# Expert products in groups of 32 places, four side by side, with overflow weights copied into slabs by VectorE, ScalarE and GpSimd

**Profile.** One profiled execution on the slowest core, in us unless ns is written; L12 is line 12 of the kernel. 1 busy time (PEld: TensorE's weight loads), 2 busy tenths in 40 slices (PEclk: granted clock), 3 DMA queues, 4 the chain that ended last, 5 costly groups with the idle time before them and its releaser, 6 DMA issues.

```text
span 1683.3 us, 31825 instructions
## 1 busy us (share of the span) xinstructions
PE 1626.1 (97%) x13603; PEld 1359.5 (81%) x13603; DVE 752.2 (45%) x1199; ACT 649.3 (39%) x1312; POOL 388.4 (23%) x348
## 2 busy tenths in 40 slices
PE   9999989999999999999999999978999999999998
PEld 8999867998899999999877898765666666666665
DVE  6875676653466656877566473261000000000111
ACT  5445576544455455445566563431100010000001
POOL 4992443310100002995334220010100000000000
PEclk9999999999999999999999999998999999999999
DMA  8544366656844646455355665732588888878773
GB/s 351 184 175 172 128 193 214 251 201 225 325 153 152 213 135 250 151 200 179 126 180 178 244 225 181 303 158 92 184 294 285 294 293 286 291 284 285 265 252 124
DMA packets 61855, 365.21 MB, mean 217 GB/s; under 512 B 7060, under 2 KB 11732, under 8 KB 24340
## 3 DMA queue, kind: packets, MB, share of 16 engines
q1 hardware_dynamic: 59524, 355.91, 59.6%
q0 software_dynamic: 2192, 7.28, 1.3%
HBM read 338.68 MB, written 24.48 MB: 216 GB/s over the span
## 4 chain that ended last, share of the span: by engine, by line
PE 87%; DVE 6%; ACT 3%; DMA 3%; issue 1%; POOL 0%; SPq 0%; ACTq 0%; DVEq 0%
PE ps L1254 27%; PE ps L620 14%; PE ps L621 14%; PE ps L622 14%; DVE wL L316 2%; PE ps L1239 1%; PE ps L1295 1%; PE ps L917 1%; PE ps L1031 1%; PE ps L1256 1%; PE ps L1057 1%; PE ps L870 1%; PE ps L1274 1%; PE ps L894 1%; DMA ring<-w_o_dram 1%
## 5 line engine op out<-in xcount | busy, mean ns | idle before, releaser
L316 DVE TENSOR_TENSOR wL<-ring,wH 128x1024 fp32r<-128x1024 f32 x284 | 362.2, 1281 | 259.5 <-ACT wH L310 256.8
L620 PE MATMUL ps<-hH,wH 128*128 128x264 f32 x1344 | 383.7, 286 | 3.0 <-DVE hL L1825 2.6
L621 PE MATMUL ps<-hL,wH 128*128 128x264 f32 x1344 | 380.8, 283 | 0.0
L622 PE MATMUL ps<-hH,wL 128*128 128x264 f32 x1344 | 380.5, 283 | 0.0
L310 ACT ACTIVATE wH<-ring 128x1024 fp32r<-128x1024 f32 x284 | 297.6, 1054 | 87.3 <-PE ps L622 86.1
L1254 PE MATMUL ps<-ring,xg_all 128*64 x1408 | 314.7, 384 | 5.9 <-ACT xg_all L1754 5.9
L1256 PE MATMUL ps<-ring,xg_all 128*64 128x256 f32 x1408 | 314.7, 384 | 0.0
L1254 PEld LDWEIGHTS ps<-ring,xg_all 128*64 128x64 f32 x1408 | 192.5, 138 | 112.4 <-issue 12.2
L620 PEld LDWEIGHTS ps<-hH,wH 128*128 128x128 f32 x1344 | 253.1, 188 | 7.8 <-issue 4.0
L621 PEld LDWEIGHTS ps<-hL,wH 128*128 128x128 f32 x1344 | 253.2, 188 | 0.1
L622 PEld LDWEIGHTS ps<-hH,wL 128*128 128x128 f32 x1344 | 252.0, 187 | 0.0
(11 more groups left out here) (393 smaller groups left out, 2198.6 us busy)
## 6 DMA issues: line engine op xcount, KB each, us to landing
ring<-x_gu_dram SPq DMA_DIRECT2D x88, 1024.0 KB, 4.8
ring<-w_in_dram SPq DMA_DIRECT2D x56, 1024.0 KB, 4.8
ring<-x_down_dram SPq DMA_DIRECT2D x44, 1024.0 KB, 4.8
ring<-w_gu_dram SPq DMA_DIRECT2D x22, 1024.0 KB, 4.9
stream<-states_dram SPq DMA_DIRECT2D x32, 512.0 KB, 4.3
ring<-w_out_dram SPq DMA_DIRECT2D x16, 1024.0 KB, 4.9
o_states_dram<-stream SPq DMA_DIRECT2D x32, 512.0 KB, 5.1
ring<-kc_dram SPq DMA_DIRECT2D x12, 1024.0 KB, 4.8
```

Of the source, the lines that this page charges most:

```text
L316: dve.tensor_tensor(wL[:, buf * PIECE:buf * PIECE + n], slot(s, half * n, n), f32(wH[:, buf * PIECE:buf * PIECE + n]), ALU.subtract).then_ ...
L620: pe.matmul(dst, wh, high(k0 + k), start=k0 + k == 0, stop=False)
L621: pe.matmul(dst, wh, low(k0 + k), start=False, stop=False)
L622: ins = pe.matmul(dst, wl, high(k0 + k), start=False, stop=k0 + k == k_all - 1)
```

**Timings so far.**

| what | value |
|---|---|
| median of 3 runs (lowest, highest) | 1679.52 us (1673.9, 1685.83) |
| profiled execution, its own time / its span | 1685.05 us / 1683.3 us |
| busy share of the span: PE, DVE, ACT, POOL | 97%, 45%, 39%, 23% |
| mean granted clock of TensorE | 0.987 |
| chain that ended last: PE / its line 1254 | 87% / 27% |
| 128x256 expert products, line 1254 and line 1256, records | 2112 and 2112 |
| expert weight loads, each landing a median 4.8 us after issue | 88 + 44 of 1024 KB |

**Computes.**

```python
def moe_swiglu(h, w_router, w_gate, w_up, w_down):
    logits = jnp.einsum('bld,de->ble', h, w_router).astype(jnp.float32)
    top_val, top_idx = lax.top_k(logits, TOP_K)
    gate = jax.nn.softmax(top_val, axis=-1)
    combine = jnp.einsum('blk,blke->ble', gate, jax.nn.one_hot(top_idx, N_EXPERTS, ...))
    out = jnp.zeros_like(h)
    for e in range(N_EXPERTS):
        act = jax.nn.silu(h @ w_gate[e]) * (h @ w_up[e])
        out = out + combine[..., e:e + 1] * (act @ w_down[e])
    return out
```

**Change tried.** Units become 32 places: eight own units and sixteen overflow units, 768 places in six quads. A quad is four products of 32 places side by side. The first product of a quad takes its weights from the block by a register, as before; own units take theirs at a fixed place; the other ten overflow units take theirs from a slab, a 128x256 copy out of the block that VectorE (four a block), ScalarE (four) or GpSimd (two) makes, again with the place in a register. Slabs are double buffered: the copies of block n wait for its landing and for the end of block n - 2. The ring gains two slots, in the `stream` buffer. Half a gather is 384 places instead of 512, the transposes of a chunk six instead of eight, a scatter six units instead of eight. The diff, cut to its core:

```diff
-UNIT, OVER, PAIRS = P // 2, NE, NE
-PLACES = PAIRS * P
+UNIT, OVER, QUADS = P // 4, 2 * NE, 6
+PLACES, HALF = QUADS * P, QUADS * P // 2
+DVE_SPREAD, ACT_SPREAD, POOL_SPREAD = (12, 9, 7, 14), (6, 13, 10, 8), (11, 15)
+SPREAD_BY_QUAD = {2: (1, 0, 0), 3: (2, 2, 0), 4: (4, 3, 0), 5: (4, 4, 2)}
+MOE_SLOTS = 6
...
+                    for n in range(MOE_BLOCKS):
+                        s, home, at = moe_slot(n, first)
...
+                            sp.wait_ge(block_done, n - MOE_SLOTS + 1)
...
-                def unit_products(g0, lower, upper, first, last):
+                def quad_products(n, g0, stationary, first, last):
...
-                        pe.matmul(group_bank(g, lo, 256, UNIT), lower(u), ring[:, bass.ds(expert_of[u] * 256 + s * BLOCK, 256)],
-                                  start=fresh, stop=last, skip_group_check=True)
-                        ins = pe.matmul(group_bank(g, lo, 256, UNIT, UNIT), upper(u), ring[:, s * BLOCK + u * 256:s * BLOCK + (u + 1) * 256],
-                                        start=fresh, stop=last, skip_group_check=True)
+                        if g in SPREAD_BY_QUAD:
+                            by_dve, by_act, by_pool = SPREAD_BY_QUAD[g]
+                            pe.wait_ge(spread_dve, SPREAD_DVE0 + len(DVE_SPREAD) * n + by_dve)
+                            if by_act:
+                                pe.wait_ge(spread_act, SPREAD_ACT0 + len(ACT_SPREAD) * n + by_act)
+                            if by_pool:
+                                pe.wait_ge(spread_pool, SPREAD_POOL0 + len(POOL_SPREAD) * n + by_pool)
+                        for j in range(4):
+                            kind, u = unit_at(g, j)
+                            if j == 0:
+                                moving = home[:, bass.ds(expert_of[u] * 256 + at, 256)]
+                            elif kind == "own":
+                                moving = home[:, at + u * 256:at + (u + 1) * 256]
+                            else:
+                                moving = slab(n, u)
+                            ins = pe.matmul(group_bank(gb, lo, 256, UNIT, UNIT * j), stationary(g, j), moving, start=fresh, stop=last, skip_group_check=True)
...
+                def spread_weights(n):
...
+                    wait_landed(dve, n, moe_first, moe_used)
+                    if n >= 2:
+                        dve.wait_ge(block_done, n - 1)
+                    _, home, at = moe_slot(n, moe_first)
+                    for i, u in enumerate(DVE_SPREAD):
+                        dve.tensor_copy(slab(n, u), home[:, bass.ds(expert_of[i] * 256 + at, 256)]).then_inc(spread_dve, 1)
...
+                    for i, u in enumerate(ACT_SPREAD):
+                        act.activation(slab(n, u), home[:, bass.ds(expert_of[i] * 256 + at, 256)], ACT.Copy).then_inc(spread_act, 1)
...
+                    for i, u in enumerate(POOL_SPREAD):
+                        pool.tensor_copy(slab(n, u), home[:, bass.ds(expert_of[i] * 256 + at, 256)]).then_inc(spread_pool, 1)
...
-                        if q_ and 1 <= f < 1 + PAIRS:
-                            scatter(q_ - 1, (f - 1,))
+                        if q_ and 3 <= f < 3 + QUADS:
+                            scatter(q_ - 1, (f - 3,))
```

More of the change, by code:

```diff
@@ L71, with unit_at @@
 POSTS, GATED = NH + 2 + RH, NH + RH
-UNIT, OVER, PAIRS = P // 2, NE, NE
-PLACES = PAIRS * P
+UNIT, OVER, QUADS = P // 4, 2 * NE, 6
+PLACES, HALF = QUADS * P, QUADS * P // 2
+PER_EXPERT = 8
 CHUNKS, QUARTERS = F_TILES, 4
-BLOCK_GROUPS, GROUP_BANKS = PAIRS // 2, 6
-UP_GROUPS, ALL_GROUPS = CHUNKS * BLOCK_GROUPS, (CHUNKS + QUARTERS) * BLOCK_GROUPS
+BLOCK_GROUPS, GROUP_BANKS = QUADS // 2, 6
+UP_GROUPS = CHUNKS * BLOCK_GROUPS
+UP_BLOCKS, MOE_BLOCKS = CHUNKS * KT, CHUNKS * KT + QUARTERS * F_TILES
 N_INFO = 1 + NE
-M_LESS, M_IOTA, M_TOK, M_FIRST, M_REST, M_STEP, M_OVER, M_EXP, M_OWN, M_VALID, N_MOE = (
-    0, 128, 1152, 1155, 1163, 1171, 1175, 1183, 1191, 1255, 1279)
+M_LESS, M_PLACE, M_TOK, M_FIRST, M_REST, M_STEP, M_OVER, M_EXP, M_OWN, M_VALID, M_ROW, N_MOE = (
+    0, 128, 896, 899, 907, 915, 923, 939, 947, 995, 1019, 1283)
+UNIT_AT = [("over", g) for g in range(QUADS)] + [("own", e) for e in range(3)] + [("over", u) for u in (6, 7, 8)] + \
+    [("own", e) for e in (3, 4, 5)] + [("over", u) for u in (9, 10, 11)] + [("own", e) for e in (6, 7)] + [("over", u) for u in (12, 13, 14, 15)]
+DVE_SPREAD, ACT_SPREAD, POOL_SPREAD = (12, 9, 7, 14), (6, 13, 10, 8), (11, 15)
+SPREAD = DVE_SPREAD + ACT_SPREAD + POOL_SPREAD
+SPREAD_BY_QUAD = {2: (1, 0, 0), 3: (2, 2, 0), 4: (4, 3, 0), 5: (4, 4, 2)}
+MOE_SLOTS = 6
+def unit_at(g, j):
+    return UNIT_AT[j * QUADS + g]
 class Steps:
@@ L147, in program @@
         xg_all, last_sq = view("xg_all", KT * PLACES, F32, split_at), view("last_sq", KT * NT, F32, split_at)
-        acts = view("acts", 4 * PLACES, F32, base)
+        spread_low = view("spread_low", 8 * 256, F32, split_at + 4 * KT * PLACES)
+        acts = view("acts", 5 * PLACES, F32, base)
         ring = sb("ring", SLOTS * BLOCK)
@@ L408, in program @@
         n_over, over_end, over_at, rest = (temp(a, 8) for a in (128, 136, 144, 152))
-        off, where, picked, blocks_past = (temp(a, 24) for a in (160, 184, 208, 232))
+        off, where, picked = (temp(a, 24) for a in (160, 184, 208))
         chosen, goal = temp(256, 6), temp(264, 6)
-        steps_all, gt, eq, steps_past = temp(272, 32), temp(304, 192), temp(496, 192), temp(688, 96)
-        is_past, eid_f, of_place, slot_info = temp(784, 64), kept(54, OVER), kept(64, 64), kept(128, N_INFO * PAIRS)
@@ L422, in xg, with moe_slot @@
             return xg_all[:, at:at + UNIT]
         def act_tile(f, lo=0, n=PLACES):
-            if f < 4:
+            if f < 5:
                 return acts[:, f * PLACES + lo:f * PLACES + lo + n]
-            return proj[:, (f - 4) * PLACES + lo:(f - 4) * PLACES + lo + n]
+            return proj[:, (f - 5) * PLACES + lo:(f - 5) * PLACES + lo + n]
+        moe_before = [16 * DEPTH * len([u for u in range(UNITS) if u % STATE_SLOTS == s]) for s in range(2)]
+        def moe_slot(n, first):
+            s = n % MOE_SLOTS
+            if s < 2:
+                return s, stream, s * BLOCK
+            return s, ring, (first + s - 2) % SLOTS * BLOCK
@@ new lines, in wait_landed, with slab @@
+        def wait_landed(eng, n, first, used):
+            s = n % MOE_SLOTS
+            nth = n // MOE_SLOTS + 1
+            if s < 2:
+                eng.wait_ge(state_in[s], moe_before[s] + 16 * nth)
+            else:
+                r_ = (first + s - 2) % SLOTS
+                eng.wait_ge(landed[r_], 16 * (used[r_] + nth))
+        def slab(n, u):
+            i = SPREAD.index(u)
+            if n % 2 == 0:
+                return spread_low[:, 256 * i:256 * (i + 1)] if i < 8 else proj[:, 14272 + 256 * (i - 8):14272 + 256 * (i - 7)]
+            return proj[:, SPREAD_AT + 256 * i:SPREAD_AT + 256 * (i + 1)] if i < 8 else conv[:, 2112 + 256 * (i - 8):2112 + 256 * (i - 7)]
@@ L441, in back_part @@
             return convR[:, u * NT:(u + 1) * NT]
-        lessR, onesR = (convR[:, PAIRS * NT + a:PAIRS * NT + a + P] for a in (0, P))
-        logit_rows = conv[0:NE, PAIRS * NT + 2 * P:PAIRS * NT + 2 * P + NT]
-        m_sig, m_a = ([tmp[:, 256 * (4 * n_ + k):256 * (4 * n_ + k + 1)] for k in range(4)] for n_ in (0, 1))
+        lessR, onesR = (convR[:, QUADS * NT + a:QUADS * NT + a + P] for a in (0, P))
+        logit_rows = conv[0:NE, QUADS * NT + 2 * P:QUADS * NT + 2 * P + NT]
+        m_sig, m_a = ([tmp[:, 256 * (3 * n_ + k):256 * (3 * n_ + k + 1)] for k in range(3)] for n_ in (0, 1))
         token_tiles = (0, P), (P, P), (SEQ, NB)
@@ L462, in program @@
         NORMS = 4
+        moe_ring = {}
         block = ctx.enter_context(nc.Block())
@@ L561, in _ @@
                 else:
-                    for n, src in enumerate([t["x_gu"][b] for b in range(CHUNKS * KT)] + [t["x_down"][b] for b in range(QUARTERS * F_TILES)]):
-                        load(src, by=(block_done, n + 1))
+                    first = r.at
+                    moe_ring["first"], moe_ring["used"] = r.at, tuple(r.used)
+                    for n in range(MOE_BLOCKS):
+                        s, home, at = moe_slot(n, first)
+                        if n < 2:
+                            sp.wait_ge(cs_v, l * NB + EARLY)
+                        elif n < MOE_SLOTS:
+                            sp.wait_ge(*free[at // BLOCK])
+                        else:
+                            sp.wait_ge(block_done, n - MOE_SLOTS + 1)
+                        src = t["x_gu"][n] if n < UP_BLOCKS else t["x_down"][n - UP_BLOCKS]
+                        sp.dma_start(home[:, at:at + BLOCK], src).then_inc(state_in[s] if s < 2 else landed[at // BLOCK], 16)
             for k in range(0, KT, 2):
@@ L574, in _ @@
             for s in range(SLOTS):
-                sp.wait_ge(landed[s], 16 * r.used[s])
+                sp.wait_ge(landed[s], 16 * (r.used[s] + MOE_BLOCKS // MOE_SLOTS))
+            for s in range(2):
```

(193 more changed lines are left out.)

87 lines of the change are left out of this document (44 added, 43 removed).

**Outcome.** Change in run time: -7.2%.

The changed kernel takes 1555.31 us (median of 4 runs, 1552.99 to 1567.92) against 1678.19 us before (median of 4): a ratio of 0.928, 95% interval 0.922 to 0.934. The profiled execution took 1554.56 us, its span is 1552.3 us; before it was 1683.3 us, so the two records are 131.0 us apart. The medians are 122.9 us apart; the record before is of an execution that took 1685.05 us, above its median.

A forecast was written before the change was run, and what follows sets the result against it. The prediction took TensorE to set the pace, with DMA beside it after the change. Savings of 48, 30, 11 and 4 us made 93, less about 14 left 80: 1600 us, range 1570 to 1645.

The forecast's parts named there:

- TensorE sets the pace before: In both stretches of the kernel before where the change acts, TensorE is busy for all 50 us, DMA 0.82 and 0.74.
- Products 32 wide run four side by side; a block costs 2.7 us: Expert blocks on TensorE: 48 records, twelve fours at about 0.22 us, 2.7 us; 2.8 with transposes, about 3.1 with scatter.
- A block needs about 3.0 us of DMA: Weight loads: 288 GB/s at 0.82 busy is 351 GB/s when full, so a 1.05 MB block needs about 3.0 us.
- a gate/up block's saving at 0.6 us: Gate/up blocks of the expert stage: 80 blocks save 0.6 us each, 48 us in all.
- The copies fit, GpSimd barely: Copies per block: VectorE 1.7 us, ScalarE 1.5, GpSimd 1.9 to 2.8; they fit and run a block ahead of TensorE.
- The way to a slower kernel: GpSimd copies take 1.9 us each, about 4.0 us a block with waits, giving about 1712 us; chance of slower 0.06.
- About 14 us lost to late copies and an idle queue: Taken off the 93 us saving for late copies, the first block's copies and a DMA queue not always full.
- 33 down blocks with scatter save 0.9 us each: Down blocks that carry scatter units in the expert stage: 33 blocks save 0.9 us each, 30 us in all.
- The other 19 blocks save 11 us, gather and last scatter 4: Remaining 19 blocks save about 0.6 us each, 11 us; shorter gather and final scatter save 4 us.

**Why the direction was right and the size too small.**

The main cause of the 123 us: TensorE needs twelve rounds of products for a 1 MB block of weights instead of sixteen (a round is the set of products that start together), and a round of four products of 32 places takes the same 0.2175 us as a round of two of 64. With two quads of each block computed twice, so sixteen rounds again and everything else as changed, the kernel took 1662.4 us, and its expert stage, from the first expert product to the final norm, took 115.2 us more than in the changed kernel; by the change the whole stage had lost 129.7 us.

Two steps of the prediction failed, and both held the gain down: a floor of 3.0 us of DMA under each block, and 14 us taken off for late copies and an idle queue.

- *TensorE sets the pace before.* Right: it is busy for all 50 us of a window before and after, at a granted clock of 1.00 both times, and four rounds put back into each block cost their full price.
- *Products 32 wide run four side by side; a block costs 2.7 us.* Right in kind, a little high in size. The prediction took 0.22 us a round from bursts of sixteen and twenty records in the trace before; measured are 0.2175 us, 2.61 us a block, and 2.74 with the transposes where 2.8 was forecast. The Trainium skill (TensorEngine Tiling (Array Packing), Theoretical Speedup) gives up to four times for a dimension of 32 or less; the trace agrees, with four records starting together and the next four 0.21 to 0.22 us later, while full-width products (128x128 against 256 columns, line 1057 before) follow one by one at the same distance, eight in 1.89 us.
- *A block needs about 3.0 us of DMA.* This step failed. It divided 288 GB/s by the busy share of 0.82 and called the 351 GB/s a ceiling. The changed kernel moved 388 GB/s at a share of 0.99, and with half of the products left out in 102 blocks it moved 419 at 1.01, a block about every 2.5 us. From 288 to 419 GB/s the rate grew 1.45 times and the share only 1.23 times, so the one divided by the other is no ceiling. The Trainium skill (HBM Reference, Specifications (TRN2)) says that a core streaming alone measures about 425 GB/s, well above its 358 GB/s share of the pair; the 419 GB/s here agree. The false floor held a gate/up block's saving at 0.6 us; a chunk of eight fell from 29.1 to 21.95 us, 0.89 us a block, 23 us more over eighty blocks. Of these 23 us the floor explains 16, for by the prediction's own 2.8 us of products a block would have saved 0.8; the rest is the size of the blocks, a little longer before and shorter after than forecast.
- *The copies fit, GpSimd barely.* They fit easily. Four on VectorE take 1.30 us, four on ScalarE 1.34, two on GpSimd 0.92, where 1.9 to 2.8 us had been estimated for GpSimd from other operations of that width. All are done about 1.3 us after they start, against 2.6 us of products. The way to a slower kernel, 1.9 us for each GpSimd copy, is thereby out: one took 0.49.
- *About 14 us lost to late copies and an idle queue.* This step failed too; the prediction gave no row for it. With the copies and their waits left out the kernel took 1553.2 us against 1555.3, ratios of 0.926 and 0.928 to the kernel before with overlapping intervals. In the records the copies cost about 1.2 us, once, ahead of the first expert product (TensorE idle for 1.89 us with them, 0.73 without), and in the windows shown of the changed kernel TensorE never waited for a load.
- *33 down blocks with scatter save 0.9 us each.* Nearly right: a quarter of eleven fell from 44.7 to 33.4 us, 1.02 us a block, 34 us where 30 were forecast.
- *The other 19 blocks save 11 us, gather and last scatter 4.* Too small: the first chunk alone, with its half of the gather, fell by 12.3 us, and the first down quarter by some 9 more. A block there pays rounds at the same price, and nothing held it at 3.0 us.
- *The clock was not in the sum.* About 4.6 of the 131.0 us between the two records are two spells at the lower level of TensorE's clock (0.42 us a round instead of 0.22) that the record before has and the changed kernel's has not. The first, 1.7 us in the first block, comes and goes: the records of the changed kernel and of the one with four slots lack it, those without copies, with the two quads computed twice and with half of the products left out have it. The second, about 3 us in the second chunk, stands in the record before alone.

The deeper ring was not in the sum either. With four slots instead of six the kernel took 1564.3 us (0.930 to 0.939 of the kernel before), 9 us more, with overlapping intervals. Runs at a like granted clock (0.986 to 0.987) are about 5 us apart, and in the record with four slots three waits for loads make the expert stage 3.6 us longer. So the two slots are worth about 4 to 5 us.

**What to carry to other kernels.**

Where TensorE is full, count rounds rather than products: if narrow products run side by side, packing four into a round was paid like two here, and the copies that brought their operands into place cost about 1 us in all, as they ran on engines that stood idle. Do not turn a DMA rate and a busy share into a ceiling by division; look in the trace for a stretch that is paced by DMA, or treat the rate as a lower bound. A queue that shows 0.99 busy may still have room: see who waits for whom first.

**What the runs showed of the hardware.**

The DMA share does not grow in proportion to the rate: 0.82 at 288 GB/s, 0.99 at 388, 1.01 at 419, for the same 1 MB blocks. A gate/up block's landing grew from a median 4.8 us to 7.6 us after the change, and was 7.1 to 7.4 us with four slots too. With six slots but sixteen rounds a block again it was 5.1 us: it follows the pace of the blocks, and the number of slots moved it little. In the windows shown of the changed kernel TensorE never waited for it.

Copies by VectorE and by GpSimd out of the same block ran beside each other: VectorE's four took 1.30 us and GpSimd's two 0.92 us, from the same start. Whether either would be faster alone was not tried.
